# Expert dots that read the token vectors from PSUM

**Profile.** The page is one execution under the profiler, slowest core; times in us unless marked ns, Lnnn a source line. Parts: engine busy times, 40 slices in busy tenths (PEclk is TensorE's granted clock), DMA queues, the critical chain, the costliest instruction groups (busy, mean ns, idle before and its releaser), DMA issues.

```text
span 3943.0 us, 37728 instructions
## 1 busy us (share of the span) xinstructions
PE 3257.5 (83%) x8088; PEld 1536.8 (39%) x8088; DVE 2309.4 (59%) x5112; ACT 1204.9 (31%) x3192; POOL 1287.1 (33%) x1180
## 2 busy tenths in 40 slices
PE   6999999999878777777787787777878787877786
PEld 2444444444433333333333333333333333333332
DVE  5435540002566667667666767676676667666764
ACT  3036650000122333333333333233333333332322
POOL 1000000001244444444444444444434444444442
PEclk8999999999999999999999999999999999999998
DMA  7310011114599999999999999999999999999997
GB/s 273 120 38 29 27 38 37 37 37 149 217 381 368 363 375 387 382 370 380 380 366 383 380 381 380 374 381 388 362 375 382 380 365 385 371 367 386 368 371 306
DMA packets 173710, 1166.99 MB, mean 296 GB/s; under 512 B 23079, under 2 KB 23207, under 8 KB 40782
## 3 DMA queue, kind: packets, MB, share of 16 engines
q0 software_dynamic: 147456, 1073.81, 69.0%
q1 hardware_dynamic: 26190, 92.52, 6.4%
HBM read 1157.83 MB, written 8.42 MB: 296 GB/s over the span
## 4 chain that ended last, share of the span: by engine, by line
PE 42%; DMA 33%; issue 9%; DVE 5%; ACT 4%; POOL 4%; ACTq 2%; POOLq 1%; DVEq 0%; SPq 0%
DMA xs<-in_uv,idx_stage 30%; PE bank L1306 18%; PE bank L1122 17%; DVE lru L1007 4%; POOL xs L491 3%; DMA lru<-in_uv,idx_stage 3%; PE bank L1254 3%; PE bank L1191 1%; ACT diag L673 1%; ACT wrow L667 1%; ACTq L669 1%; PE bank L1096 1%; ACT gact L664 1%; PE bank L1276 1%; POOL lru L491 0%
## 5 line engine op out<-in xcount | busy, mean ns | idle before, releaser
L1306 PE MATMUL bank<-lru,diag 128*128 128x512 f32 x2048 | 1026.4, 659 | 352.1 <-ACT diag L673 352.1
L1306 PE MATMUL bank<-xs,diag 128*128 128x512 f32 x2048 | 973.9, 631 | 238.2 <-ACT diag L673 237.9
L491 POOL DMA_INDIRECT lru<-in_uv,idx_stage x512 | 599.6, 1171 | 977.1 <-PE bank L1306 874.3
L1007 DVE SCALAR_TENSOR_TENSOR lru<-lru,wgt 128x1024 bf16<-128x1024 f32 x512 | 621.5, 1226 | 399.3 <-DMA lru<-in_uv,idx_stage 375.4
L491 POOL DMA_INDIRECT xs<-in_uv,idx_stage x512 | 602.8, 1177 | 663.2 <-PE bank L1306 558.3
L1007 DVE SCALAR_TENSOR_TENSOR lru<-xs,wgt 128x1024 bf16<-128x1024 f32 x512 | 622.4, 1226 | 326.8 <-DMA xs<-in_uv,idx_stage 315.5
L1306 PEld LDWEIGHTS bank<-lru,diag 128*128 128x128 f32 x2048 | 422.3, 211 | 887.6 <-issue 501.0
L1306 PEld LDWEIGHTS bank<-xs,diag 128*128 128x128 f32 x2048 | 401.7, 201 | 772.8 <-issue 466.8
L664 ACT ACTIVATE gact<-dots 128x4 f32<-128x4 f32 x256 | 52.6, 205 | 1793.9 <-DVE lru L1007 1793.8
L1122 PE MATMUL bank<-hT,wgt 128*128 128x512 f32 (+1 forms) x1280 | 529.1, 574 | 10.8 <-ACT lru L630 4.9
L1122 PEld LDWEIGHTS bank<-hT,wgt 128*128 128x128 f32 x1280 | 244.1, 191 | 291.5 <-issue 279.4
(11 more groups left out here) (202 smaller groups left out, 2441.6 us busy)
## 6 DMA issues: line engine op xcount, KB each, us to landing
ybT<-in_w_mod SPq DMA_DIRECT2D x10, 2048.0 KB, 7.7
wgt<-in_w_in SPq DMA_DIRECT2D x36, 512.0 KB, 4.0
lru<-in_uv,idx_stage POOLq DMA_INDIRECT x512, 8.7
xs<-in_uv,idx_stage POOLq DMA_INDIRECT x512, 9.7
hT<-in_wq SPq DMA_DIRECT2D x10, 512.0 KB, 8.2
hT<-in_w_mod SPq DMA_DIRECT2D x2, 2048.0 KB, 18.1
xs<-in_x SPq DMA_DIRECT2D x2, 2048.0 KB, 14.2
wgt<-in_wl SPq DMA_DIRECT2D x8, 512.0 KB, 6.6
```

The lines of the kernel that those rows point to most:

```text
L491: pool.indirect_dma_start(out=ring[k % RING], out_offset=None, in_=t_in["uv"], in_offset=bass.IndirectOffsetOnAxis(ap=idx_stage[:, k:k + 1 ...
L1007: last = STT(dot_junk[:, k % 2, :], ring[k % RING][:, 0:D], 1.0, h2_cur, ALU.mult, ALU.mult, accum_out=dots[:, k:k + 1])
L1306: last = mm(bank[c][:, :], diag[:, k % BATCH, :], ring[k % RING][:, D + c * H:D + (c + 1) * H], start=False, stop=False, skip_group_check= ...
```

**Starting point.**

- median of 3 runs: 3960.0 us (3947.73 to 3960.17)
- profiled execution: 3945.01 us, span 3943.0 us
- mean granted TensorE clock: 0.943 of full speed
- PE / DVE / ACT / POOL busy, share of the span: 83% / 59% / 31% / 33%
- gathers' queue, share of 16 DMA engines' span: 69.0%, 1073.81 MB

**Reference program.**

```python
def peer_block(xb, wq, keys, u_tab, v_tab):
    T = xb.shape[0]
    q = (xb @ wq).reshape(T, PEER_HEADS, 2, PEER_HALF_DIM).astype(jnp.float32)
    s = jnp.einsum('thpd,hpkd->thpk', q, keys.astype(jnp.float32))
    sv, si = lax.top_k(s, PEER_TOPK)
    ...
    top_s, pos = lax.top_k(cand, PEER_TOPK)
    eidx = jnp.take_along_axis(cidx, pos, axis=-1)
    g = jax.nn.softmax(top_s, axis=-1)
    u = jnp.take(u_tab, eidx, axis=0)
    act = jax.nn.gelu(jnp.einsum('thkd,td->thk', u, xb).astype(jnp.float32))
    v = jnp.take(v_tab, eidx, axis=0)
    return jnp.einsum('thk,thkd->td', (g * act).astype(xb.dtype), v)
```

**Patch.** Two of the eight PSUM banks become one tensor `h2_psum` of 128 x 1024. At the start of each tile VectorE copies the token vectors there instead of into `h2_cur` in SBUF, and each dot reads them from there. Banks 6 and 7 keep their names in the mixer. The scores move from bank 6 to bank 5, and the transposed query from bank 5 to the second half of bank 4, whose first half holds the query.

```diff
--- before.py
+++ after.py
@@ -146,7 +146,9 @@
         h2T = wgt[:, 0:1024].rearrange("p (k n) -> p k n", k=KD)
         h2_next, h2_cur, x1_front, x1_end, acc_sb, norm2_row = (wgt[:, j * D:(j + 1) * D] for j in range(1, 7))
 
-        bank = [ctx.enter_context(nc.psum_tensor(f"bank{i}", [P, H], f32)) for i in range(8)]
+        bank = [ctx.enter_context(nc.psum_tensor(f"bank{i}", [P, H], f32)) for i in range(6)]
+        h2_psum = ctx.enter_context(nc.psum_tensor("h2_psum", [P, D], f32))
+        bank += [h2_psum[:, 0:H], h2_psum[:, H:D]]
 
 
         W_LATE = 7
@@ -650,7 +652,7 @@
 
             def copy_qT(f):
                 act.wait_ge(qT_done, f + 1)
-                nc.scalar.activation(qT_sb[:, :, :].rearrange("p a n -> p (a n)"), bank[5][:, 0:2 * P], ACT.Copy)\
+                nc.scalar.activation(qT_sb[:, :, :].rearrange("p a n -> p (a n)"), bank[4][:, 2 * P:4 * P], ACT.Copy)\
                     .then_inc(qT_copied, 1)
 
             def soft_exp(f):
@@ -960,7 +962,7 @@
 
                 if p == 0:
                     dve.wait_ge(score_done, f + 1)
-                    nc.vector.tensor_copy(s_sb[:, :, :].rearrange("p a n -> p (a n)"), bank[6][:, 0:2 * NK])\
+                    nc.vector.tensor_copy(s_sb[:, :, :].rearrange("p a n -> p (a n)"), bank[5][:, 0:2 * NK])\
                         .then_inc(score_copied, 1)
                     dve.drain()
                 top16(s_sb[:, p, :], s_rep[:, :], key_val[:, p, :], key_idx[:, p, :])
@@ -1004,7 +1006,7 @@
 
                 for k in range(b * BATCH, (b + 1) * BATCH):
                     dve.wait_ge(landed[k % RING], 16 * (TOPK // RING * j + k // RING + 1))
-                    last = STT(dot_junk[:, k % 2, :], ring[k % RING][:, 0:D], 1.0, h2_cur, ALU.mult, ALU.mult,
+                    last = STT(dot_junk[:, k % 2, :], ring[k % RING][:, 0:D], 1.0, h2_psum[:, :], ALU.mult, ALU.mult,
                                accum_out=dots[:, k:k + 1])
                     if k % BATCH == BATCH - 1:
                         last.then_inc(dots_done, 1)
@@ -1041,7 +1043,7 @@
                     pick_keys(j + AHEAD, 1)
 
             def tile_body(i, first, last):
-                nc.vector.tensor_copy(h2_cur, h2_next)
+                nc.vector.tensor_copy(h2_psum[:, :], h2_next)
                 dve.drain()
                 with dve.Fori(0, END_AT) as h:
                     head(i * PH + h, True)
@@ -1281,14 +1283,14 @@
                 pe.wait_ge(q_copied, f + 2)
                 pe.wait_ge(qT_copied, f + 1)
                 for p in range(2):
-                    last = nc.tensor.transpose(bank[5][:, p * P:(p + 1) * P], q_sb[:, p * P:(p + 1) * P], ident)
+                    last = nc.tensor.transpose(bank[4][:, (2 + p) * P:(3 + p) * P], q_sb[:, p * P:(p + 1) * P], ident)
                 last.then_inc(qT_done, 1)
 
             def scores(f, h):
                 pe.wait_ge(qT_copied, f + 2)
                 pe.wait_ge(score_copied, f + 1)
                 for p in range(2):
-                    last = mm(bank[6][:, p * NK:(p + 1) * NK], qT_sb[:, p, :],
+                    last = mm(bank[5][:, p * NK:(p + 1) * NK], qT_sb[:, p, :],
                               keys_T[:, ds(2 * h + p, 1), :].rearrange("p a n -> p (a n)"), start=True, stop=True)
                 last.then_inc(score_done, 1)
```

**Estimate beforehand.** The prediction took DMA transfers as nearly the bound of the expert stage. From a 3960 us start, its one gain, 128 x 0.24 = 31 us of earlier issues, gave 3,929 us, range 3,885 to 3,964 us.

**Outcome.** Change in run time: -1.0%.

| | before | changed |
|---|---|---|
| first measurement, median | 3953.86 us (4 runs) | 3913.22 us (4 runs, 3904.23 to 3923.22) |
| ratio, 95% interval | | 0.9899 [0.9864, 0.9934] |
| profiled execution, span | 3943.0 us | 3908.6 us |
| mean granted TensorE clock | 0.943 | 0.942 |

What follows compares the result with a forecast made beforehand.

Steps and rivals of the forecast that it cites:

- one term of it: Expert stage, gather ring: one issue in each of 128 turns on the path, 0.24 us less each, 31 us.
- The hold and its reading: GpSimd gather issue: 0.94 us outside a dot; begun inside a two-SBUF-operand dot, it ends about 0.85 us after it.
- Every issue at 0.94 us: 1,024 gather issues on GpSimd: 0.94 us each instead of the mean 1.17 us, 240 us of GpSimd time in all.
- The dots keep their time: VectorE dots in the expert stage: stay at 1.23 us, as PSUM costs no more per column.
- The forecast of the slower outcome: Dots reading PSUM: 0.1 us more each, last dot of 256 batches delays weights, 26 us, 3,985 us; slower 0.10.
- The shared bank is free: Bank shared by query and transposed query: order of use kept, copy out already awaited; given nothing.
- The transfers nearly bound the stage, so little of 240 us is paid back: Expert stage: DMA share 0.95, so at most 5% of some 2,800 us, about 130 us; little of 240 us on path.
- The sum: Whole kernel: 31 us saved, nothing for the shared bank; 3,929 us, faster 0.64, within 0.3% 0.26.

**Why the prediction was right, and where one term of it was not.**

**The main cause.** A dot with both inputs in SBUF held the issue of a gather on GpSimd until the dot was over. The change took the hold away, and in the profiled executions the 16 DMA engines were without a packet of the gathers for 118 us instead of 151 us, 33 us less, while the span fell by 34.4 us (3943.0 to 3908.6 us). A second trace of the changed kernel has 125 us. That less reading of SBUF made the transfers themselves faster is not what the traces show: their large packets took 2710 us before, 2709 and 2722 us in the two traces after. With the dots put back on SBUF and all the rest of the change kept, the gain was gone: ratio 1.0007 [0.9987, 1.0026] to the kernel before, where the change had 0.9899 [0.9864, 0.9934] and, timed again, 0.9907 [0.9884, 0.9929].

**The hold and its reading: right.** The prediction read from two timeline rows that an issue started inside a dot ends some 0.85 us after it and is otherwise 0.94 us long. In a kernel with only the dots of the `xs` slots on PSUM, 68 issues begun inside an SBUF dot, at least 0.2 us before its end, took 1.53 us on average and ended 0.81 us after the dot, and 70 begun so inside a PSUM dot took 0.95 us, in the same 1,000 us. With only the dots of the `lru` slots on PSUM it was 1.56 us (59 issues) and 0.94 us (76). That rules out the dot's output, its ring slot and its length as the reason; the second SBUF operand is what differed. The Trainium skill states this rule, page "SBUF — State Buffer", section "Who interferes with whom": a VectorE instruction with two SBUF inputs contends with a GpSimd instruction that reads SBUF, and one with at most one SBUF input does not, outside the two-port modes. The gather's indices lie in SBUF (`idx_stage`), and the traces agree: 1.53 beside 0.95 us.

**Every issue at 0.94 us: nearly.** The mean is 0.95 us. The issues took 232 us less in all, where 240 us were forecast, and GpSimd was busy 251 us less. The rest is the copy of the eight indices ahead of each turn of the ring, which the prediction left out: it was held too, 0.34 us before and 0.20 us after on average. It ended 5.8 us before the issue behind it began, and in the kernel with only the dots of the `lru` slots on PSUM it was free (0.21 us) with nothing gained, so it is not the cause. The few long issues left stand inside other VectorE work with its sources in SBUF. In the changed kernel's timeline the first two rows are VectorE's, the third GpSimd's:

```profile
2562.18 1.28 DVE L1029 SCALAR_TENSOR_TENSOR wgt<-wgt,small,yT 128x1024 f32<-128x1024 f32 x1
2563.39 0.69 DVE L1053 COPY wgt<-wgt 128x1024 f32<-128x1024 f32 x1
...
2563.44 1.45 POOL L493 DMA_INDIRECT xs<-in_uv,idx_stage  x1 [0.78 <-PE bank L1308]
```

The copy ends at 2564.08 and the issue at 2564.89, again 0.81 us later.

**The dots keep their time: right, from rows that did not show it.** 1221 ns after, 1226 ns before. The prediction took it from 685 ns for 512 columns with a PSUM operand and 1226 ns for 1,024 without; that is 1.34 beside 1.20 ns a column, so the rows by themselves do not say that PSUM costs no more. If all 1,024 differences of 5 ns had been on the path they would be 5 us of the 41, so the dots' own time cannot be the cause. The forecast of the slower outcome, 0.1 us more for each dot, did not come.

**The shared bank is free: right.** The prediction gave nothing to the query and the transposed query sharing a bank. With the new banks kept and the dots back on SBUF the time was the old one, ratio 1.0007.

**The transfers nearly bound the stage, so little of 240 us is paid back: right.** 34 to 41 us were, inside the bound that the prediction put at 5% of 2,800 us (which is 140 us, not 130). TensorE's clock is not the main cause: in the profiled executions it stood at its lower level, 1.2 GHz, for 402 us of the time after 1,100 us before and 408 us after, and for 475 us in the second trace of the changed kernel. The clock does go with the scatter between runs of one kernel, though which follows which is not shown. A straight line of time against mean granted clock, at a clock of 0.938, gives 3949 us for the 49 later runs of the kernel before and 3922 us for the 10 of the changed kernel: 27 us of the gain stand at an equal clock.

**The sum: right in size, mis-sized in its term.** The prediction took one issue in each of the 128 turns of the ring to be on the path and gave it the mean hold, 128 x 0.24 = 31 us. The issue that counts most is the first of each eight, but its hold was not the mean: it took 1.41 us before and 0.96 us after, 0.45 us less, 58 us over 128 turns. Only part of that was paid. With all holds removed from the gathers into the `lru` slots, this first one among them, the kernel gained 22 us by the ratio and 16 us by the medians, about a third of the 58 us. The trace suggests why: even this issue found 2.1 us of transfers queued ahead of it on average. So the term had a hold only about half of the real one, a share of one where about a third was paid, and nothing for the other issues, which brought the rest of the 34 to 41 us. That 31 us came near is in part luck. Of the 16 us between the forecast of 3929 us and the measured 3913 us, 6 us are the starting point, 3960 us from three runs where four gave 3953.86 us.

**Which issues count.** The other seven find 4 to 7 us of transfers queued, and holding the four of them that fill `xs` slots costs nothing as long as the `lru` ones, the first among them, are held as well. With only the holds on gathers into the `lru` slots removed the kernel took 3929.64 us, ratio 0.9945 [0.9922, 0.9969]; with only those on gathers into the `xs` slots removed it took 3950.7 us, ratio 1.0004 [0.9984, 1.0024], though each of 512 issues had become 0.23 us shorter. The last part of the gain, from 0.55% to about 0.95%, came only with both, so the holds on the `xs` gathers do cost something once the others are gone; the noise leaves this step barely shown. In the trace with only the lru issues freed, the idle time ahead of the first `xs` gather had grown from 19 to 46 us, so the gap had partly moved there; that rests on one trace.

**What stays open.** That a late issue alone, with no hold, costs the same was tried five times and not settled. The delays missed their size: a memset with a drain made it 5 us, empty instructions nothing, memsets alone 0.14 to 0.15 us. GpSimd has a gap of 0.76 us between a slot coming free and the issue, in which most of an added operation disappears. The times with 0.14 to 0.15 us of delay, 3916 to 3922 us, cannot be told from the changed kernel's 3917 us. With the gathers into the `lru` slots late, the one trace has 137 us without a packet, beside 118 and 125 us in the changed kernel; with only the first of each eight late it has 120 us. So the way from the hold to the idle transfers is argued from the order of the records, while the hold, and the loss of the whole gain with it, are shown.

**What to carry to other kernels.**

Where GpSimd issues the transfers, look in the timeline for issues that begin inside a long VectorE instruction with two SBUF inputs; moving one input that stays put for a whole tile into PSUM freed them here at no price in VectorE time (1221 beside 1226 ns), for two of the eight PSUM banks. Price the gain not by the mean hold times the number of issues but by the hold of those issues that find the transfer queue nearly empty, and check in the records what stands ahead of each. Here 512 issues that found 4 to 7 us of transfers queued became 0.23 us shorter each, and nothing was gained.

**What the hardware showed that was not expected.**

- A GpSimd drain waited for the gather issued before it: with a small memset and a drain ahead of each issue, the next one began 0.79 us after the last landing (median), 6.4 us apart, and the kernel took 7670.74 us.
- A memset of 0.42 us between the wait for a slot and the issue made the issue only 0.14 us later, and four empty instructions made it no later at all.
- A float32 copy of 128x1024 from SBUF to SBUF, with one input, held an issue just as a two-input instruction did: 1.45 us, ended 0.81 us after the copy. A float32 copy of 128x256 out of PSUM did not: the 12 issues that began inside one in the changed kernel's trace after 1,100 us took 0.94 us each.
